# Other places for the latent turns of a context FFN, gating ahead of the weight split, and another order of the first products, in a fused transformer layer

## What was changed

The four latent turns of "C" go from b = 18, 20, 22, 24 to b = 23, 25, 27, 29, with their standard deviations (from b = 17 to b = 22), normalizations, modulations and low parts. In the last inner job of each part of "L1", VectorE gates the hidden tile ahead of `split_lo`, and, for the blocks whose sums it forms itself, forms them ahead of the tile's low part. The turn of the second context tile goes to other PSUM banks than the first one's; it no longer waits for the first one's modulation, and the context products of "V" wait for both. At the start, the four turned latent tiles use three pairs of banks, the fourth tile is normalized by VectorE and not by ScalarE, and the first two dense products of inner job 0 stand ahead of the fourth adaptive block.

```diff
@@ -44,7 +44,7 @@
 FFN_PARTS = {"L1": (11, 11), "C": (22,), "L2": (11, 11)}
 OUT_STEPS = {11: (3, 4, 4), 22: (4, 4, 4, 4, 3, 3)}
 LAST_ORDER = [(0, 0), (0, 1), (0, 2), (0, 3), (1, 0), (1, 1), (2, 0), (2, 1), (1, 2), (2, 2), (1, 3), (2, 3)]
-FIRST_TURN = (5, 0)
+FIRST_TURN = (5, 0, 2, 5)
 HALF_BANKS = {"L": ((2, 3, 0, 1), (5, 6, 4, 2)), "C": ((0, 1), (2, 3))}
 BIG = 1e30
 
@@ -301,7 +301,8 @@
         ada_row_ps = ps[:, 7, 0:256]
         ada_ps = ps[:, 7, 256:260].rearrange("p (a b) -> p a b", b=2)
         first_row_ps = [ps[:, b, 0:256] for b in (7, 4)]
-        first_ada_ps = [ps[:, b, 0:8].rearrange("p (u a b) -> p u a b", u=2, b=2) for b in (3, 5, 5, 5)]
+        first_ada_ps = [ps[:, b, c:c + 8].rearrange("p (u a b) -> p u a b", u=2, b=2)
+                        for b, c in ((4, 384), (5, 0), (5, 0), (5, 0))]
         cols_ps = ps[:, 4, 256:256 + N_ROWS]
 
         def x_of(what, i):
@@ -342,7 +343,7 @@
 
             if PRE["lat", 1, 0] <= q < PRE["ctx", 1, 0]:
                 return (4, 5) if (q - PRE["lat", 1, 0]) % 2 == 0 else (6, 7)
-            return (5, 6) if q < PRE["lat", 1, 0] else (6, 7)
+            return (5, 6) if q < PRE["lat", 1, 0] else (6, 7) if q == PRE["ctx", 1, 0] else (4, 5)
 
         def ada_slot(m):
 
@@ -871,8 +872,8 @@
                         wait_done(i)
                         act.wait_ge(s_hid, max(idx - 1, 0) if j else idx)
                         nc.scalar.activation(glu[:, j % 2, 0:n], ps[:, hidden_bank(tag, part, j), 0:n], ACT.Silu).then_inc(s_silu, 1)
-                        if tag == "C" and b in (5, 17):
-                            std_of(*(("post", "lat", 0) if b == 5 else ("pre", "lat", 1)), 0, TL)
+                        if tag == "C" and b == 5:
+                            std_of("post", "lat", 0, 0, TL)
                             nc.scalar.preload_act_table_set("silu_and_others")
                         act.wait_ge(s_hf, idx + 1)
                         nc.scalar.activation(hid_hi[:, j, :], glu[:, j % 2, 0:n], ACT.Copy).then_inc(s_hidhi, 1)
@@ -896,13 +897,13 @@
                     if b == 9:
                         gate_spread(act, 0, 0)
                 if tag == "C":
-                    if b in (18, 20, 22, 24):
-                        modulate(PRE["lat", 1, (b - 18) // 2], 0, 4)
-                    if b in (19, 21, 23, 25):
-                        modulate(PRE["lat", 1, (b - 19) // 2], 4)
-                        high_part(PRE["lat", 1, (b - 19) // 2])
-                    if b == 26:
-                        nc.scalar.preload_act_table_set("sqrt_and_others")
+                    if b == 22:
+                        std_of("pre", "lat", 1, 0, TL)
+                    if b in (23, 25, 27, 29):
+                        modulate(PRE["lat", 1, (b - 23) // 2], 0, 4)
+                    if b in (24, 26, 28, 30):
+                        modulate(PRE["lat", 1, (b - 24) // 2], 4)
+                        high_part(PRE["lat", 1, (b - 24) // 2])
                     if b == 3:
                         gate_row(1)
                     if b == 4:
@@ -930,7 +931,7 @@
 
             def take_turned(i):
                 act.wait_ge(s_fturned, i + 1)
-                b = FIRST_TURN[i % 2]
+                b = FIRST_TURN[i]
                 nc.scalar.activation(xnT[:, :, i * P:(i + 1) * P], ps[:, b:b + 2, :].rearrange("p a (b c) -> p (a b) c", c=P),
                                      ACT.Copy).then_inc(s_xnT, 1)
 
@@ -957,9 +958,8 @@
             take_turned(0)
             std_of("pre", "lat", 0, 2, 3)
             first_normalize(2)
+            std_of("pre", "lat", 0, 3, 4)
             take_turned(1)
-            std_of("pre", "lat", 0, 3, 4)
-            first_normalize(3)
             take_turned(2)
             take_turned(3)
             act.wait_ge(s_xnT, TL)
@@ -1404,20 +1404,26 @@
                         i, idx = JOB[tag, "in", part, j], HID[tag, part, j]
                         if ada_of(i) is not None and not for_latent_alone(ada_of(i)):
                             ada_out(ada_of(i))
-                        if i not in (0, L2_FIRST):
+                        glu_first = tag == "L1" and j == tiles - 1
+                        if i not in (0, L2_FIRST) and not glu_first:
                             split_lo(i + 2)
                         gate_weights(i + 3)
                         wait_done(i)
                         dve.wait_ge(s_silu, idx + 1)
                         hf = glu[:, j % 2, 0:n]
                         nc.vector.tensor_tensor(hf, ps[:, hidden_bank(tag, part, j) + 1, 0:n], hf, ALU.mult).then_inc(s_hf, 1)
+                        if glu_first:
+                            split_lo(i + 2)
+                            if for_latent_alone(ada_of(i)):
+                                ada_out(ada_of(i))
+                                ada_take(ada_of(i + 1))
                         dve.wait_ge(s_hidhi, idx + 1)
                         nc.vector.tensor_tensor(hid_lo[:, j, :], hf, hid_hi[:, j, :].bitcast(F32), ALU.subtract
                                                 ).then_inc(s_hid, 1)
                         between(tag, b)
-                        if ada_of(i) is not None and for_latent_alone(ada_of(i)):
+                        if ada_of(i) is not None and for_latent_alone(ada_of(i)) and not glu_first:
                             ada_out(ada_of(i))
-                        if ada_of(i + 1) is not None:
+                        if ada_of(i + 1) is not None and not (glu_first and for_latent_alone(ada_of(i))):
                             ada_take(ada_of(i + 1))
                         b += 1
                     for half in range(2):
@@ -1471,10 +1477,10 @@
                         scale_of(1)
                     if 13 <= b <= 16:
                         statistics("pre", "lat", 1, b - 13)
-                    if b in (19, 21, 23, 25):
-                        low_part(PRE["lat", 1, (b - 19) // 2])
-                    if b in (17, 18, 20, 22):
-                        normalize("lat", 1, 0 if b == 17 else (b - 16) // 2)
+                    if b in (22, 24, 26, 28):
+                        normalize("lat", 1, (b - 22) // 2)
+                    if b in (24, 26, 28, 30):
+                        low_part(PRE["lat", 1, (b - 24) // 2])
 
 
             def first_add(i):
@@ -1544,7 +1550,10 @@
                     dve.wait_ge(s_cols_ps, 1)
                     nc.vector.tensor_copy(cols[:, 0:N_CONST], cols_ps[:, 0:N_CONST]).then_inc(s_cols, 1)
                 first_statistics(i)
-            first_scale(TL - 1)
+            reciprocal_std("pre", "lat", 0, TL - 1)
+            dve.wait_ge(s_fturned, TL - 2)
+            nc.vector.tensor_scalar(first_xn[1], xl[:, TL - 1, :], mv[:, TL - 1, 0:1], rstd[:, TL - 1:TL], ALU.subtract, ALU.mult
+                                    ).then_inc(s_fxn, 1)
             first_rows(0)
             dve.wait_ge(s_w[0], 64)
             raw, hi, _ = weights(0)
@@ -1557,10 +1566,10 @@
                     first_weights_lo(1, pair)
                 first_low(2 * pair)
                 first_low(2 * pair + 1)
+                if pair == 0:
+                    first_weights_lo(1, 0)
                 if pair < 3:
                     first_rows(pair + 1)
-                if pair == 0:
-                    first_weights_lo(1, 0)
             for pair in range(4):
                 first_weights_lo(2, pair)
             lg = cols[:, R_LB:R_LB + 16].rearrange("p (d l h) -> p d l h", d=2, l=2)
@@ -1923,7 +1932,7 @@
 
             def turn(q):
                 pe.wait_ge(s_xn, q + 1)
-                if PRE["lat", 1, 0] < q < PRE["ctx", 1, 0]:
+                if PRE["lat", 1, 0] < q < PRE["lat", 2, 0] and q != PRE["ctx", 1, 0]:
                     pe.wait_ge(s_mod, q - 1)
                 elif q and q != PRE["lat", 2, 1]:
                     pe.wait_ge(s_mod, q)
@@ -2058,8 +2067,8 @@
                         pe.wait_ge(s_mod, PRE["ctx", 0, TC - 1] + 1)
                         gate_turn(0)
                 if tag == "C":
-                    if b in (18, 20, 22, 24):
-                        turn(PRE["lat", 1, (b - 18) // 2])
+                    if b in (23, 25, 27, 29):
+                        turn(PRE["lat", 1, (b - 23) // 2])
                     if b in (3, 4):
                         gate_turn(b - 2)
                     if b == 18:
@@ -2094,10 +2103,10 @@
 
             def first_turn(i):
                 pe.wait_ge(s_fxn, i + 1)
-                if i >= 2:
-                    pe.wait_ge(s_xnT, i - 1)
+                if i == 3:
+                    pe.wait_ge(s_xnT, 1)
                 for k in range(KT):
-                    ins = nc.tensor.transpose(ps[:, FIRST_TURN[i % 2] + k // 4, (k % 4) * P:(k % 4 + 1) * P],
+                    ins = nc.tensor.transpose(ps[:, FIRST_TURN[i] + k // 4, (k % 4) * P:(k % 4 + 1) * P],
                                               first_xn[i % 2][:, k * P:(k + 1) * P], ident[:, :])
                 ins.then_inc(s_fturned, 1)
 
@@ -2143,18 +2152,20 @@
```

(21 more changed lines are left out.)

## What the kernel has to compute

```python
D_MODEL, SEQ, CTX_LEN, D_FF = 1024, 512, 256, 2816

def modulate(x, m, i):
    return layer_norm(x) * (1.0 + m[:, 3 * i]) + m[:, 3 * i + 1]

def residual_post_norm(x, y, gate, weight, gain, bias):
    return layer_norm(DN_ALPHA * x + weight * gate * y, gain, bias)

def swiglu(h, w_in, w_out):
    gate, up = jnp.split(h @ w_in, 2, axis=-1)
    return (jax.nn.silu(gate) * up) @ w_out

m = silu(c) @ w_ada + b_ada;  mc = silu(c_ctx) @ w_ada + b_ada
x  = residual_post_norm(x,  swiglu(modulate(x,  m,  0), ffn1_w_in, ffn1_w_out), m[2],  0.5, ...)
xc = residual_post_norm(xc, swiglu(modulate(xc, mc, 0), ffn1_w_in, ffn1_w_out), mc[2], 0.5, ...)
y  = token_mixer(modulate(x, m, 1), modulate(xc, mc, 1), ...)
x  = residual_post_norm(x, y, m[5], 1.0, ...)
x  = residual_post_norm(x, swiglu(modulate(x, m, 2), ffn2_w_in, ffn2_w_out), m[8], 0.5, ...)
```

## Where the time went without the edit

| | |
|---|---|
| median of 3 runs | 1365.4 us (1363.83 to 1366.72) |
| profiled execution, time | 1364.56 us |
| its span | 1362.8 us, mean granted TensorE clock 0.995 |
| TensorE busy | 1331.8 us (98%), 7296 matmuls |
| weight loads of TensorE | 1114.8 us (82%) |
| VectorE busy | 750.7 us (55%) |
| ScalarE busy | 522.7 us (38%) |
| GpSimd busy | 79.1 us (6%) |
| HBM read | 171.74 MB, 128 GB/s over the span |
| chain that ended last | TensorE 83%, VectorE 6%, ScalarE 4%, queue of SyncE 3% |

### Profiler output for the unedited kernel

How to read it: one execution, slowest core, us unless ns; L and a number is a source line. 1 busy time by engine, 2 the same in 40 slices (tenths; PEclk the granted TensorE clock), 3 DMA queues, 4 the chain that set the end, 5 groups by cost and what they waited for, 6 DMA issues and landing times.

```text
span 1362.8 us, 17761 instructions
## 1 busy us (share of the span) xinstructions
PE 1331.8 (98%) x7296; PEld 1114.8 (82%) x7296; DVE 750.7 (55%) x1018; ACT 522.7 (38%) x728; POOL 79.1 (6%) x83
## 2 busy tenths in 40 slices
PE   8999999999999999999999999999999999999997
PEld 5777778888789999877888788887798888888886
DVE  5543227566665777645136778777754333433356
ACT  5535112222212545646234655565663222222211
POOL 1000000000000000000102112210000000000000
PEclk8999999999999999999999999999999999999999
DMA  9965555465554766453022121214325333333211
GB/s 319 292 178 154 189 171 160 138 184 177 178 180 124 201 181 189 142 175 119 23 73 67 38 57 47 63 47 140 93 63 155 87 109 114 93 93 107 93 62 62
DMA packets 206399, 175.00 MB, mean 128 GB/s; under 512 B 6906, under 2 KB 175464, under 8 KB 206320
## 3 DMA queue, kind: packets, MB, share of 16 engines
q1 hardware_dynamic: 197816, 142.74, 36.0%
q0 software_dynamic: 7808, 29.46, 6.5%
q10 hardware_dynamic: 696, 1.68, 0.3%
HBM read 171.74 MB, written 2.11 MB: 128 GB/s over the span
## 4 chain that ended last, share of the span: by engine, by line
PE 83%; DVE 6%; ACT 4%; SPq 3%; issue 2%; DMA 1%; DVEq 0%; ACTq 0%
PE ps L1884 26%; PE ps L1886 26%; PE ps L1885 26%; SPq L666 1%; ACT w_hi L813 1%; DVE w_lo L1262 1%; PE ps L1910 1%; SPq L662 1%; PE ps L1920 1%; PE ps L1931 1%; ACT hfull L842 1%; SPq L678 1%; PE ps L2326 1%; PE ps L2313 1%; DMA w_raw<-w_mix_out 0%
## 5 line engine op out<-in xcount | busy, mean ns | idle before, releaser
L1884 PE MATMUL ps<-h_hi,w_lo 128*128 128x512 f32 (+1 forms) x1120 | 392.3, 350 | 2.4 <-DVE w_lo L1262 1.2
L1885 PE MATMUL ps<-h_lo,w_hi 128*128 128x512 f32 (+1 forms) x1120 | 387.8, 346 | 0.0
L1886 PE MATMUL ps<-h_hi,w_hi 128*128 128x512 f32 (+1 forms) x1120 | 387.8, 346 | 0.0
L1262 DVE TENSOR_TENSOR w_lo<-w_raw,w_hi 128x2048 fp32r<-128x2048 f32 (+1 forms) x107 | 237.3, 2219 | 203.5 <-ACT w_hi L813 203.5
L813 ACT ACTIVATE w_hi<-w_raw 128x2048 fp32r<-128x2048 f32 (+1 forms) x107 | 198.4, 1854 | 356.2 <-PE ps L1886 321.9
L1884 PEld LDWEIGHTS ps<-h_hi,w_lo 128*128 128x128 f32 x1120 | 211.7, 189 | 34.7 <-issue 6.8
L1886 PEld LDWEIGHTS ps<-h_hi,w_hi 128*128 128x128 f32 x1120 | 211.7, 189 | 27.1
L1885 PEld LDWEIGHTS ps<-h_lo,w_hi 128*128 128x128 f32 x1120 | 211.8, 189 | 25.3
L1884 PE MATMUL ps<-h_hi,half_lo 128*128 128x512 f32 (+1 forms) x272 | 101.9, 375 | 2.1 <-issue 0.9
L1413 DVE TENSOR_TENSOR glu<-ps,glu 128x512 f32<-128x512 f32 (+1 forms) x66 | 39.4, 598 | 112.6 <-ACT glu L873 112.6
L1886 PE MATMUL ps<-h_hi,half_hi 128*128 128x512 f32 (+1 forms) x272 | 97.6, 359 | 0.0
(11 more groups left out here) (273 smaller groups left out, 1789.4 us busy)
## 6 DMA issues: line engine op xcount, KB each, us to landing
w_raw<-ffn_w_in SPq DMA_DIRECT2D x124, 512.0 KB, 5.2
w_raw<-ffn_w_out SPq DMA_DIRECT2D x60, 512.0 KB, 3.9
ada_block<-w_ada POOLq DMA_DIRECT2D x28, 1024.0 KB, 5.7
half_raw<-w_mix_in SPq DMA_DIRECT2D x48, 256.0 KB, 3.3
ada_block<-w_ada SPq DMA_DIRECT2D x6, 1024.0 KB, 9.6
w_raw<-ffn_w_in SPq DMA_DIRECT2D x32, 128.0 KB, 6.0
w_raw<-w_mix_in SPq DMA_DIRECT2D x8, 512.0 KB, 4.2
w_raw<-ffn_w_out SPq DMA_DIRECT2D x12, 256.0 KB, 4.1
```

The source lines that it names most:

```text
L1262: nc.vector.tensor_tensor(lo, raw, hi.bitcast(F32), ALU.subtract).then_inc(s_lo[s], 1)
L1884: nc.tensor.matmul(dst, s_low, m_high, start=start, stop=False)
L1885: nc.tensor.matmul(dst, s_high, m_low, start=False, stop=False)
L1886: return nc.tensor.matmul(dst, s_high, m_high, start=False, stop=stop)
```

## Forecast, written ahead of the run

The prediction took the kernel to be bound by TensorE, busy for 1331.8 of 1362.8 us. Its terms, 1.2 + 2.3 + 0.4 + 0.5 = 4.4 us, gave 1361.0 us, range 1359.0 to 1364.0.

## Measured

Run time stayed within half a per cent, down by 0.22%.

The changed kernel takes 1362.05 us (median of 12 runs, 1360.08 to 1364.09) against 1365.02 us (12 runs, 1363.11 to 1366.88): ratio 0.9978, 95% interval 0.9971 to 0.9986, so 3.0 us faster. The profiled execution took 1361.28 us, its span is 3.4 us shorter than that of before.

The account below looks back on a forecast made before the run.

Parts of the forecast that it names:

- Bound by TensorE, so that only waits count: Whole kernel: TensorE busy 1331.8 of 1362.8 us, no product removed or shortened, so time falls only by its waits.
- Context FFN, 2.3 us forecast: Latent turns in the context FFN: TensorE's waits of 1.30 and 1.29 us should both go, net 2.3 us.
- a new one of 0.3 us behind two additions: Context FFN, near the end of the first half: possible new wait, two additions standing ahead of a split, about 0.3 us.
- The slower ending that was allowed for: Output jobs: weight splits late by 1 us in four jobs, second pair at start late; near 1368.5 us, chance 0.06.
- Last inner jobs, 1.2 us forecast: End of latent FFN: waits of 0.41 us (gated tile) and 0.99 us (adaptive row) shrink, 1.2 us of 1.4.
- Second context turn, 0.4 us forecast: Turn of the second context tile: no longer waits for the first one's modulation, 0.4 us.
- Start, 0.5 us gain forecast: Start: fourth normalization leaves ScalarE, first dense pair comes earlier, adaptive block of 1.07 us goes behind it; 0.5 us gained.

## Afterwards

### Why the kernel is 3.0 us faster and not 4.4

**The main cause.** The change gains by waits of TensorE that fall away while its work stays the same (1331.8 us busy before, 1331.5 after). The largest part is the move of the four latent turns into the output jobs of the context FFN: alone it made the kernel 2.1 us faster (1363.2 against 1365.27 us), and in the traces of before and after the lead, by which the same instruction starts earlier than before, grows by 2.44 us over this stage. The gating order and the other banks alone gave 2.0 us (1363.47 against 1365.45 us), by the trace 0.85 and 0.55 us. The new start alone cost 1.1 us (1366.41 against 1365.27 us, ratio 1.0009, interval 1.0000 to 1.0018). The three sum to 3.0 us, what the whole change gave; by the ratios they are 2.2, 1.6 and -1.2 us, 2.6 us in all, and each is uncertain by about 1.2 us, so the close sum is partly luck.

**Bound by TensorE, so that only waits count: right for what was gained.** In the traces of before and after, every microsecond that was won in a stage stayed to the end: 3.40 us of lead behind the value products, 3.41 us at the last weight split 680 us later. In the nine other traces 1.0 to 2.5 us were lost on the way, to products at a lower clock and not to waits (last section).

**Context FFN, 2.3 us forecast: right in size, not in its parts.** The forecast counted two waits of TensorE that would go, less a new one of 0.3 us behind two additions. The old waits, 1.30 us for the normalized tile behind two table loads and 1.29 us for a split behind the modulation, went as said, and with them a smaller one of 0.32 us for a split and a pause of 0.2 us at 596.57 us that no list of waits has. But the new wait is 1.24 us and stands ahead of the third turn: the job before that turn has three k tiles and lasts 4.1 us, while high part (1.92), low part (2.29) and normalization with its reciprocal (1.0) take 5.2 us in a row. With the normalization ahead of the weight split the wait was gone in the trace and the lead 1.0 us larger. This chain is what the forecast left out; it fits beside a job of four k tiles (5.4 us) and not beside this one. More fell away than was counted and more came anew, so it is luck that 2.44 us lie near 2.3. The slower ending that was allowed for, with the weight split late in four jobs by 1 us each, did not come.

**Last inner jobs, 1.2 us forecast: 0.85 us by the trace.** The forecast took two waits at the end of the first latent FFN to go nearly whole, 0.41 us for the gated tile and 0.99 us for the row of adaptive sums. The first went, and was worth more than listed: the next weight split gained 0.71 us (371.01 after 362.34 us, before 371.25 after 361.87). The wait for the adaptive row became only 0.85 us: counted from the same weight split, the row was ready 0.85 us earlier (9.42 us behind it, before 10.27), but TensorE reached it 0.71 us earlier, too (8.57, before 9.28). The difference of 0.14 us is all that this wait shrank by. A wait that is ended by a chain which starts at the same event shrinks only by the difference of the two gains.

**Second context turn, 0.4 us forecast: 0.55 to 0.6 us.** The wait was listed with 0.40 us, and the forecast took that as its price. But a listed wait begins at the modelled end of the product before, while without a wait the next instruction starts before that end. In the kernels before and after:

```profile
638.82 0.39 PE L1886 MATMUL ps<-w_hi,h_hi 128*128 128x512 f32 x1
639.61 1.06 PE L1931 MATMUL ps<-ident,xn 128*128 128x128 f32 x8 [0.40 <-ACT hfull L842]
```

```profile
636.02 0.39 PE L1895 MATMUL ps<-w_hi,h_hi 128*128 128x512 f32 x1
636.25 1.03 PE L1940 MATMUL ps<-ident,xn 128*128 128x128 f32 x8
```

The turn starts 0.79 us behind its neighbour before, and 0.23 us after: 0.56 us.

**Start, 0.5 us gain forecast: a cost of about 1 us; this step failed in its sign.** The forecast counted a gain because the fourth normalization leaves ScalarE and the first product comes earlier. The first dense product did come 1.30 us earlier, but the adaptive block of 1.07 us that had filled TensorE's wait was now to be done behind it, so the second pair started only 0.10 us earlier (34.40 against 34.50 us). That leaves 0.1 us of gain, not 0.5, and it does not make a cost.

One cost that the forecast left out is TensorE's clock. Before, two waits of 0.46 and 0.91 us stood ahead of the first product; now one of 1.92 us does. In two of four profiled executions with the new start the granted clock then fell to 0.5, TensorE's lower level of 1.2 GHz, for about 3 us, and products of 0.23 us took 0.43 us: 1.46 and 1.54 us lost. In one of them it was down from the first product on, in the other from the sixth. In none of three with the old start did it fall, and in none of four where useless products filled the wait. The Trainium skill, TensorE: Matmul & The Clock Gate, says in its section on HAM oscillation that a wait for data between two bursts of matmuls can throttle the array, so that the next burst starts cold. In that section's case the waits are for DMA and about 3 to 5 us long; here the clock fell behind one of 1.92 us in two executions and stayed up behind waits of 1.92 and 1.79 us in two others.

Two of four against none of three can be chance, but the mean granted clock, which is on record for every run, points the same way. It was 0.9944 over 41 runs of the kernels with the new start (three of the four kernels have the other changes, too), 0.9952 over 98 runs with the old start, and 0.9952 over 43 with the wait filled. The difference of 0.0008 of the span is 1.1 us, with a standard error of about 0.0003 (0.5 us).

That the clock is the whole cost is not shown. The new start alone took 1366.41 us against 1365.27 (ratio 1.0009, 1.0000 to 1.0018); with 1.6 us of useless products in the wait 1365.16 against 1365.09 (1.0003, 0.9994 to 1.0012); with 2.7 us of them 1366.28 against 1365.45 (1.0007, 0.9999 to 1.0016), though the clock was up and the second pair started at 34.40 us there, too. The intervals overlap, and the changed kernel gained nothing clear by filling either (2.2 and 3.7 us faster than before by the ratios, 3.0 without).

A second thing hides at the start: the third job waited 0.64 us for its last weight piece in the profile of the change, where no wait is listed for the kernel before. But it waited 0.90 us in an execution with the old start, too, so the wait is not peculiar to the new one. In both, ScalarE had waited for the load of that piece before it could split it (1.16 and 1.05 us), so it is a matter of when the loads land. With the third job's pieces ahead of the fourth's the wait was gone (start at 54.32 us), and the kernel was 3.3 us faster than before against 3.0: no difference that these runs can tell.

**The forecast as a whole.** 1361.0 us against 1362.05, inside the range of 1359.0 to 1364.0. The way was right, the size too large by 1.4 us, and by the runs of the parts the start accounts for about that much: 0.5 us of gain counted, about 1 us of cost found. The other misses, -0.35, +0.14 and +0.15 us, nearly cancel.

### What to carry to other kernels

In a kernel that one engine fills, work is moved to give the helpers room, and the room is the shortest job that the chain must fit under, not the usual one. A listed wait can be worth more than its number where neighbouring products overlap: one listed with 0.40 us cost 0.56 us. An earlier first product is worth nothing if the work that had filled the wait is only put behind it, and may be worth less if short waits merge into a long one, behind which TensorE's clock fell in some executions here. Two traces that repeat each other can be laid side by side by one recurring instruction; the difference of its starts locates a gain of 0.5 us that the medians of a dozen runs don't show. Where the same code scatters, as the start did here by 1.8 us, it shows nothing.

### What the runs showed of the hardware

TensorE's granted clock fell behind a wait of 1.9 us at the start in two profiled executions of four with the same start code, and not in the other two. A wait of 3.07 us ahead of a turn near 977 us, which the change doesn't touch, shows the same: in nine of eleven profiled executions the granted clock was down behind it and the rest of the kernel 1.0 to 2.5 us later, and in two, those of before and after, it was not. By stretch of 4 us behind that wait, before, and with only the turns moved:

```profile
978.00:982.00 4.00, 3.96 (x23) 3.40 (x24) 2.34 (x6) 3.42 (x11) 0.00 (x0) 1.00 0.00 0
```

```profile
976.00:980.00 4.00, 3.68 (x15) 3.10 (x16) 2.55 (x6) 3.27 (x10) 0.00 (x0) 0.64 0.00 0
```

That is most of why the span of one profiled execution says little about a change of 1 us here: with only the gating and banks changed, the lead of 2.47 us at 960 us had fallen to nothing at the end.
